# A gated linear recurrence in a hybrid encoder layer: halo units handled as one chunk of 512 tokens, and z blocks issued three units ahead

## The edit

Halo units no longer reset the scan every 64 tokens: one scan runs over all 512, the decay is taken to the end of the halo in a single exponential (forward with the last column as bias), the kv product of the four 128-token tiles is summed in one PSUM region, and one copy puts it into the state. The first two gate steps of a halo unit write the Y1 buffer rather than X. For all units, z runs three units ahead rather than two, and its block stands just before the kv matmuls rather than first in the step. Counts of semaphores change accordingly (vs(n) counts state steps: one for a halo unit, four for a local one).

```diff
+def vs(n):
+    return 3 * loc(n - 1) + n if n > 0 else 0
...
@@ kvmat
                 for m in range(4):
                     c = slice(m * 128, m * 128 + 128)
+                    if not local:
+                        ins = e.matmul(bkv(n)[:, 0:128], lhsT=KET[n % 2][:, c], rhs=VH[:, (g % 5) * 4 + m, h * 128:(h + 1) * 128],
+                                       start=(m == 0), stop=(m == 3))
+                        continue
@@ TensorE order
-            for n in range(-2, 20):
+            zblk(0)
+            vblk(0)
+            vblk(1)
+            zblk(1)
+            vblk(2)
+            vblk(3)
+            zblk(2)
+            for n in range(0, 20):
                 z, o = n + 2, n - 1
-                zblk(z)
-                if n >= 0:
-                    tmat(n)
-                    vblk(4 + n)
-                else:
-                    vblk(2 * n + 4)
-                    vblk(2 * n + 5)
+                tmat(n)
+                vblk(4 + n)
                 if o >= 0 and unit(o)[3]:
                     omat(o)
                 if z < 20 and unit(z)[3]:
                     qhblk(z)
-                if n >= 0:
-                    kvmat(n)
+                zblk(n + 3)
+                kvmat(n)
 
             for n in range(20, 41):
-                z, o, k = n + 2, n - 1, n - 29
+                o, k = n - 1, n - 29
                 bo = 20 <= o < 40 and unit(o)[3]
-                if z < 40:
-                    zblk(z)
                 if n < 40:
                     tmat(n)
                 if o < 40 and unit(o)[3]:
                     omat(o)
                 if bo:
                     ghblk(o)
+                if n + 3 < 40:
+                    zblk(n + 3)
                 if n < 40:
                     kvmat(n)
@@ fgate
                 x = X[z % 2][:, 1:513]
+                w = x if local else Y1[z % 2][:, :]
                 e.wait_ge(S["pz"], z + 1)
-                if z >= 2:
+                if local:
                     e.wait_ge(S["vke"], z - 1)
-                e.activation(out=x, in_=BZ, func=AF.Exp, scale=-1.0, bias=dc(D_NZ + 4 * d + h)).then_inc(S["ae"], 1)
+                elif z >= 2:
+                    e.wait_ge(S["akx"], z - 1)
+                    if loc(z - 2) > 0:
+                        e.wait_ge(S["vqe"], loc(z - 2))
+                e.activation(out=w, in_=BZ, func=AF.Exp, scale=-1.0, bias=dc(D_NZ + 4 * d + h)).then_inc(S["ae"], 1)
...
+                if not local and z >= 2:
+                    e.wait_ge(S["vke"], z - 1)
+                e.activation(out=SIG[z % 2][:, :], in_=w, func=AF.Exp, scale=-1.0).then_inc(S["asg"], 1)
@@ decay
+                if not local:
+                    e.wait_ge(S["vsc"], u + 1)
+                    if d == 0:
+                        e.activation(out=X[u % 2][:, 1:513], in_=y[:, :], func=AF.Exp, scale=-1.0, bias=y[:, 511:512]).then_inc(S["akx"], 1)
+                    else:
+                        e.activation(out=X[u % 2][:, 1:513], in_=y[:, :], func=AF.Exp).then_inc(S["akx"], 1)
+                    return
@@ scan
+                if not local:
+                    one = dc(D_ONE).broadcast_to([128, 512])
+                    if d == 0:
+                        e.tensor_tensor_scan(out=y[:, :], data0=one, data1=x[:, 1:513], initial=0.0, op0=ALU.mult, op1=ALU.add).then_inc(S["vsc"], 1)
+                    else:
+                        e.tensor_tensor_scan(out=y[:, :], data0=x[:, 0:512], data1=one, initial=0.0, op0=ALU.add, op1=ALU.mult).then_inc(S["vsc"], 1)
+                    return
@@ state
+                if not local:
+                    e.tensor_copy(out=YC[:, h, :], in_=bkv(n)[:, 0:128]).then_inc(S["vst"], 1)
+                    return
```

More of the change, by code:

```diff
@@ L460, in kvmat @@
                 if n > 0:
-                    e.wait_ge(S["vst"], 4 * n)
+                    e.wait_ge(S["vst"], vs(n))
                 for m in range(4):
                     c = slice(m * 128, m * 128 + 128)
+                    if not local:
+                        ins = e.matmul(bkv(n)[:, 0:128], lhsT=KET[n % 2][:, c], rhs=VH[:, (g % 5) * 4 + m, h * 128:(h + 1) * 128],
+                                       start=(m == 0), stop=(m == 3))
+                        continue
                     ins = e.matmul(bkv(n)[:, c], lhsT=KET[n % 2][:, c], rhs=VH[:, (g % 5) * 4 + m, h * 128:(h + 1) * 128], start=True, stop=True)
@@ L492, in ytile @@
                     e.wait_ge(S["wo1"], 16)
-                    e.wait_ge(S["vst"], 80)
+                    e.wait_ge(S["vst"], vs(20))
                 e.wait_ge(S["voh"], 4 * (k // 4 + 1))
@@ L539, in _ @@
             ypart(12, (7,))
-            e.wait_ge(S["vst"], 160)
+            e.wait_ge(S["vst"], vs(40))
             e.wait_ge(S["vo"], 16)
@@ L631, in fgate @@
                 x = X[z % 2][:, 1:513]
+                w = x if local else Y1[z % 2][:, :]
                 e.wait_ge(S["pz"], z + 1)
-                if z >= 2:
+                if local:
                     e.wait_ge(S["vke"], z - 1)
-                e.activation(out=x, in_=BZ, func=AF.Exp, scale=-1.0, bias=dc(D_NZ + 4 * d + h)).then_inc(S["ae"], 1)
+                elif z >= 2:
[3 more added lines that the diff above has]
+                e.activation(out=w, in_=BZ, func=AF.Exp, scale=-1.0, bias=dc(D_NZ + 4 * d + h)).then_inc(S["ae"], 1)
                 e.wait_ge(S["ae"], z + 1)
-                e.activation(out=x, in_=x, func=AF.Ln, bias=dc(D_ONE)).then_inc(S["al1"], 1)
+                e.activation(out=w, in_=w, func=AF.Ln, bias=dc(D_ONE)).then_inc(S["al1"], 1)
                 e.wait_ge(S["al1"], z + 1)
-                e.activation(out=SIG[z % 2][:, :], in_=x, func=AF.Exp, scale=-1.0).then_inc(S["asg"], 1)
+                if not local and z >= 2:
+                    e.wait_ge(S["vke"], z - 1)
+                e.activation(out=SIG[z % 2][:, :], in_=w, func=AF.Exp, scale=-1.0).then_inc(S["asg"], 1)
                 e.wait_ge(S["asg"], z + 1)
@@ L650, in decay @@
                 d, g, h, local = unit(u)
[L651 to L660, removed]
+                y = Y1[u % 2]
+                if not local:
[5 more added lines that the diff above has]
+                    return
+                e.wait_ge(S["vsu"], loc(u))
+                e.activation(out=X[u % 2][:, 1:513], in_=y[:, :], func=AF.Exp, scale=-1.0 if d == 0 else 1.0).then_inc(S["akx"], 1)
+                e.wait_ge(S["akx"], u + 1)
+                e.activation(out=y[:, :], in_=y[:, :], func=AF.Exp, scale=1.0 if d == 0 else -1.0).then_inc(S["aqx"], 1)
+                e.wait_ge(S["vps"], loc(u))
+                if loc(u - 2) > 0:
+                    e.wait_ge(S["vst"], vs(u - 1))
+                    e.wait_ge(S["gs"], 2 * loc(u - 2))
                 e.activation(out=CM[u % 2][:, :], in_=PSM[u % 2][:, :], func=AF.Exp).then_inc(S["acm"], 1)
@@ L892, in _ @@
                 for h in range(4):
-                    c = 0 if d == 0 else 40
+                    c = 8 if d == 0 else 32
                     ins = e.memset(TOT[d][h][:, c:c + 1], 0.0)
@@ L930, in scan @@
                 t1 = t1.rearrange("p (m a) -> p m a", a=2)[:, :, 0:1].broadcast_to([128, 4, 64])
-                e.wait_ge(S["vto"], n + 1)
+                e.wait_ge(S["vto"], loc(n))
                 e.tensor_tensor(out=half, in0=half, in1=t1, op=ALU.subtract).then_inc(S["vsu"], 1)
                 pr = (tt[:, c:c + 8] if d == 0 else tt[:, c + 1:c + 9]).rearrange("p (m a) -> p m a", a=2)
-                if n >= 2:
-                    e.wait_ge(S["acm"], n - 1)
+                if loc(n - 2) > 0:
+                    e.wait_ge(S["acm"], loc(n - 2))
                 e.tensor_tensor(out=PSM[n % 2][:, :], in0=pr[:, :, 0], in1=pr[:, :, 1], op=ALU.add).then_inc(S["vps"], 1)
@@ L974, in state @@
                 e.wait_ge(S["pKV"], n + 1)
-                e.wait_ge(S["acm"], n + 1)
+                if local:
+                    e.wait_ge(S["acm"], loc(n))
                 if n > 0 and loc(n - 1) > 0:
                     e.wait_ge(S["gs"], 2 * loc(n - 1))
+                if not local:
+                    e.tensor_copy(out=YC[:, h, :], in_=bkv(n)[:, 0:128]).then_inc(S["vst"], 1)
+                    return
                 for i in range(4):
@@ L983, in state @@
                     dst = YC[:, h, :] if i == 3 else YR[:, m if d == 0 else m - 1, :]
[L984 to L989, removed]
+                    e.wait_ge(S["vst"], vs(n) + i if i > 0 else vs(n - 3))
+                    if i == 3:
                         e.wait_ge(S["gs"], 2 * (loc(n) - 1) + 1)
@@ L1173, in carry @@
                 m0 = 0 if d == 0 else 3
-                e.wait_ge(S["vst"], 4 * (n - 4) + 4)
+                e.wait_ge(S["vst"], vs(n - 3))
                 e.tensor_scalar(out=S16[n % 2][:, m0 * 128:m0 * 128 + 128], in0=YC[:, h, :], scalar1=CM[n % 2][:, m0:m0 + 1],
@@ L1179, in between @@
                 m1 = 1 - unit(n)[0]
-                e.wait_ge(S["vst"], 4 * n + 3)
+                e.wait_ge(S["vst"], vs(n) + 3)
```

## The program it belongs to

```python
f = lb + (1 - lb) * sigmoid(z);  log_f = log(f);  k = 1 - f
def step(S, inp):                      # one chunk of 64 tokens
    b = cumsum(log_f, time); b_last = b[-1]
    o_inter = (q * exp(b)) @ S
    a = q_t . exp(b_t - b_s) . k_s     for s <= t
    S = exp(b_last) * S + (k * exp(b_last - b)).T @ v
    return S, o_inter + a @ v
o_h = o_fwd + o_bwd                    # one scan in each direction
o_h = o_h * rsqrt(mean(o_h**2) + eps) * gain * silu(g_h)
y = concat(o_a, o_h) @ w_out + b_out;  out = LayerNorm(alpha * x + y)
```

## Baseline

| what | value |
|---|---|
| time, median of 3 runs | 622.66 us (621.34 to 624.02) |
| profiled execution: its own time, its span | 621.57 us, 620.0 us |
| PE busy | 501.6 us (81%) |
| DVE busy | 442.9 us (71%) |
| ACT busy | 399.6 us (64%) |
| POOL busy | 147.2 us (24%) |
| chain that ended last | PE 42%, ACT 18%, DVE 14%, issue 13%, DMA 9% |
| first gate step (L635), 40 times: idle of ACT before it | 67.3 us, of which 51.7 ended by PE's z block |
| granted TensorE clock, 390 to 405 us | 0.61 |

### One profiled run, no edit

One profiled execution on the slowest core, in us unless ns is written; L12 is line 12 of the kernel. 1 busy time (PEld: TensorE's weight loads), 2 busy tenths in 40 slices (PEclk: granted clock), 3 DMA queues, 4 the chain that ended last, 5 costly groups with the idle time before them and its releaser, 6 DMA issues.

```text
span 620.0 us, 11842 instructions; the slowest of 8 cores (613.2 to 620.0 us)
## 1 busy us (share of the span) xinstructions
PE 501.6 (81%) x3488; PEld 239.4 (39%) x3488; DVE 442.9 (71%) x821; ACT 399.6 (64%) x662; POOL 147.2 (24%) x143
## 2 busy tenths in 40 slices
PE   0699959998998787899999984577788998887890
PEld 0244524544544433344444442233333334333330
DVE  1144547886888746687888885467878988989674
ACT  2254346665767746678887876458858878885542
POOL 5020300010000110012111121020113546547576
PEclk9999988998999979999999998668889999999996
DMA  8999963095135560000000006300040221231324
GB/s 131 175 193 170 211 129 119 2 189 127 62 119 126 99 110 2 1 2 2 2 1 2 1 2 147 57 2 2 1 137 1 103 103 70 101 104 69 126 113 170
DMA packets 16382, 50.81 MB, mean 82 GB/s; under 512 B 1824, under 2 KB 7392, under 8 KB 14784
## 3 DMA queue, kind: packets, MB, share of 16 engines
q0 software_dynamic: 7824, 19.14, 19.5%
q1 hardware_dynamic: 8496, 30.91, 15.3%
HBM read 56.86 MB, written 8.39 MB: 105 GB/s over the span
## 4 chain that ended last, share of the span: by engine, by line
PE 42%; ACT 18%; DVE 14%; issue 13%; DMA 9%; POOL 2%; DVEq 1%; ACTq 1%; POOLq 0%; SPq 0%
PE pr L243 17%; PE ps L243 11%; DMA stg<-tab 5%; PE pv L482 5%; DMA xt<-xG 3%; ACT x L637 3%; ACT x L635 3%; ACT sig L639 2%; DVE y L917 2%; ACT px L601 2%; ACT x L641 2%; DVE ke L944 2%; PE pv L322 2%; PE pv L472 1%; DVE p L846 1%
## 5 line engine op out<-in xcount | busy, mean ns | idle before, releaser
L243 PE MATMUL ps<-xt,w 128*128 128x512 bf16 x576 | 149.7, 407 | 0.0
L243 PE MATMUL pr<-xt,w 128*128 128x512 bf16 x384 | 94.0, 391 | 0.0
L243 PEld LDWEIGHTS ps<-xt,w 128*128 128x128 bf16 x576 | 57.2, 103 | 64.9 <-issue 17.1
L1181 POOL TENSOR_TENSOR s<-yr,cm 128x384 bf16<-128x384 f32 x32 | 26.4, 826 | 196.5 <-DVE yr L991 196.5
L635 ACT ACTIVATE x<-ps,der 128x512 f32<-128x512 f32 x40 | 27.5, 687 | 67.3 <-PE ps L243 51.7
L601 ACT ACTIVATE px<-ps 128x928 f32<-128x928 f32 (+1 forms) x48 | 46.0, 958 | 12.4 <-PE ps L297 12.3
L243 PE MATMUL pr<-w,xs 128*128 128x512 bf16 x160 | 37.2, 389 | 20.4 <-DMA w<-w_in 18.0
L243 PEld LDWEIGHTS pr<-xt,w 128*128 128x128 bf16 x384 | 35.0, 100 | 42.3 <-issue 6.4
L243 PE MATMUL pr<-w,xt 128*128 128x512 bf16 x192 | 45.8, 383 | 0.6 <-DVE vh L905 0.5
L917 DVE TENSOR_TENSOR_SCAN y<-m,x 128x512 f32<-128x512 bf16 x20 | 24.5, 1225 | 24.6 <-ACT x L641 24.6
L1175 POOL TENSOR_SCALAR s<-yc,cm 128x128 bf16<-128x128 f32 x32 | 24.4, 761 | 64.5 <-ACT cm L661 64.5
(11 more groups left out here) (127 smaller groups left out, 1007.7 us busy)
## 6 DMA issues: line engine op xcount, KB each, us to landing
stg<-tab SPq DMA_DIRECT2D x12, 896.0 KB, 5.5
lnb<-xN SPq DMA_DIRECT2D x16, 512.0 KB, 3.5
out<-lnb SPq DMA_DIRECT2D x15, 512.0 KB, 2.7
w<-w_in POOLq DMA_DIRECT2D x5, 1024.0 KB, 11.3
xt<-xG POOLq DMA_DIRECT2D x4, 1024.0 KB, 29.7
w<-w_in POOLq DMA_DIRECT2D x3, 768.0 KB, 57.7
xt<-xE POOLq DMA_DIRECT2D x4, 512.0 KB, 8.7
w<-w_out POOLq DMA_DIRECT2D x2, 1024.0 KB, 12.8
```

What stands on the lines that cost most here:

```text
L243: ins = e.matmul(out, lhsT=lhs(k), rhs=rhs(k), start=(k == 0), stop=(k == 7))
L1181: e.tensor_tensor(out=S16[n % 2][:, m1 * 128:m1 * 128 + 384].rearrange("p (m c) -> p m c", m=3), in0=YR[:, :, :], in1=CM[n % 2][:, m1:m1 + ...
```

## Measured

Run time went down by 1.1%.

The changed kernel takes 615.53 us (median of 4 runs, 614.75 to 616.16) against 622.03 us of the kernel before on the same chip: a ratio of 0.989, 95% interval 0.9863 to 0.9917. It is faster by some 6.5 us, not by the 23.5 us that were forecast, and lies outside the forecast range of 590 to 611 us.

What follows compares the result with a forecast made beforehand. The bound was taken to differ by stage: a ScalarE-TensorE circle through z in the backward halo, buffer waits forward, PE or VectorE nearly full elsewhere. 13 + 5 + 0.5 + 5, some 23.5 us off 622.7, gave 599 us, range 590 to 611.

Steps and rivals of the forecast that it cites:

- The circle in the backward halo opens: Backward halo: z issued before kv opens the 8.1 us circle of exponential, ket, kv and z; about 13 us off.
- The forward halo: Forward halo, units 6.7 us apart: early gate steps in the other buffer let two overlap; about 5 us off four units.
- Forward local units: Forward local stretch: PE is busy 14.35 of 15 us and leaves no room; 0 to 1 us off.
- The steps between the halo and the first output tile: Backward local units before output tiles: no separate term; only the next two or three after the halo put at 6 to 6.5 us.
- The forecast's own way to end slower: Some 30 local units: z ahead of kv delays the state chain by a third of 1.74 us each; near 628 us.
- The stage with output tiles: Where output tiles run: of the 8% VectorE leaves free over some 92 us, about 5 us come off.
- the circle through z: Where output tiles run: the same circle as in the backward halo exists, with VectorE busy 13.72 of 15 us.
- Its work there is unchanged: Where output tiles run: VectorE, busy 13.72 of 15 us, keeps the same work after the change.
- The last 70 us stay as they are: End of the kernel: the 70 us after the last z do not change.

## Afterwards

### Why the prediction was wrong

The direction was right, the size was not: 23.5 us were forecast, 6.5 us measured. **The main cause of the shortfall is z's new place (ahead of the kv matmuls) in the five steps from unit 25 on, where it stands inside a circle that the forecast did not price; the second is the stage with output tiles, where another circle held the step.** With z left in mid-step (ahead of kv) up to step 24 and put behind the sum of squares from step 25 on, and nothing else altered, the kernel took 607.26 us, 0.9739 of the kernel before, against 0.989 for the change as made. Those five steps took 48.6 us in it, 49.5 before and 56.9 in the changed kernel. Stretches are told from "ket" to "ket", the ScalarE copy of the transposed keys that comes once in each of the 40 units.

- *The circle in the backward halo opens: 13 us.* Measured 12.8 us (46.8 to 34.0 from ket 19 to ket 25). Right, and it needs both halves of the change: the halo work alone left 46.4 us, the order of z alone 37.5 us.
- *The forward halo: 5 us.* Measured 3.5 us. The mechanism, a buffer that the key product frees late, was half of the truth: with the halo work alone, early gate steps in the other buffer and all, ket 0 to 2 took 12.4 us on five cores and 14.0 to 14.1 on three (13.7 before); with the order of z alone it stayed at 13.7; with both it is 10.2. The term was sized too large by 1.5 us.
- *Forward local units: 0 to 1 us.* Measured a loss of 0.4 us; TensorE is full there (14.31 of 15 us). Right in kind.
- *The steps between the halo and the first output tile.* They stood in the sum with no term: this is the step that failed. The forecast looked for what z waits for and not for what waits behind z. In local units the output matmuls, the gate block (for the output gate), kv and the sum of squares form a circle with ScalarE, VectorE and GpSimd, once per step. Before, z (1.89 us in such a step) ran while that circle was away from TensorE. In mid-step it makes one piece of 16 matmuls with the gate block, 4.75 to 6.19 us, while TensorE idles 2.7 us elsewhere in the step. TensorE's granted clock fell in this stretch from 0.90 to 0.82 of full speed, between its levels of 1.2 and 2.4 GHz; with z behind the sum of squares it was 0.89. The loss is 7.4 us. Much of it came by way of the clock: the five pieces took 26.4 us together, while such a piece takes 3.62 us in the next stage at a clock of 1.00. By these rows an estimate of the circle at full clock is 9.6 us (10.73 - 4.75 + 3.62), against 9.35 before. The forecast's own way to end slower named the mechanism, but spread it thinly over 30 units; it struck in five. (Its sum does not come out either: 30 times a third of 1.74 us is 17.4 us, which against the 18 us of the halos gives some 622 us and not 628.)
- *The stage with output tiles: 5 us, from VectorE's remaining 8%.* Measured nothing (99.6 us before, 100.5 after, ket 30 to ket 39). The step that failed here is that the circle through z sets the beat and that VectorE's free time could be had by opening it. VectorE's waits for the scores fell from 4.6 us over seven steps to 1.0 us, so VectorE hardly waits for TensorE any more; but the steps only went from 11.7 to 11.6 us, as a circle of VectorE and GpSimd had been that long before (see below the list). VectorE came to its output product earlier, while GpSimd was in the middle of a LayerNorm add, and the product took 1.74 us instead of 0.85 to 1.24. "Its work there is unchanged" failed with it: the instructions are the same, their length is not. With that add cut to 16 columns in the changed kernel (its result is then incomplete) the product took 0.74 us and the steps 10.5 us instead of 11.6. Moving the product away from the add only made the scan long in its place, 1.95 us, and left the steps at 11.4 to 11.6.
- *The last 70 us stay as they are.* From ket 39 to the end 52.3 and 53.0 us. Right.

The circle in the stage with output tiles shows in the kernel before:

```profile
500.01 2.37 POOL L1196 TENSOR_TENSOR lnb<-lnb,lnp 128x1024 f32<-128x1024 f32 x1
...
502.52 2.36 POOL L1207 TENSOR_TENSOR lnb<-lnb,lnp 128x1024 f32<-128x1024 f32 x1
...
504.19 1.24 DVE L1021 SCALAR_TENSOR_TENSOR oh<-o,cst,ge 128x512 bf16<-128x512 f32 x1
...
511.57 2.37 POOL L1196 TENSOR_TENSOR lnb<-lnb,lnp 128x1024 f32<-128x1024 f32 x1
```

GpSimd's LayerNorm product and add end at 504.88. VectorE's output product ends 0.55 us later, and it does so in every such step of both kernels, wherever it started. Then come the scan, the products and the state steps on VectorE with hardly a gap, GpSimd's carried states, and GpSimd's next LayerNorm product at 511.57: 11.56 us round. In the changed kernel the same way round takes 11.58 us (493.85 to 505.43). An earlier start of the output product is thus only a longer output product, and the 0.1 us a step that was won from ket 30 to 37 is what lay between the beat before and this circle. In the kernel with z behind the sum of squares from step 25 on, the product grows from 0.97 to 1.75 us over the steps of this stage, and GpSimd's beat stays at 11.56 to 11.59 us throughout. With the add cut (0.22 us instead of 2.36) this way round is some 2 us shorter, and the steps come down to VectorE's own work, 10.5 us.

Sum of the table: 0.9 lost at the start, 3.5 won, 0.4 lost, 12.8 won, 7.4 lost, 0.9 lost, 0.7 lost, which makes 5.9 us between the two profiled spans, with rounding.

What stays open: how the 7.4 us would divide between z's own time and the clock, as no run holds the clock still, and why the last two steps with a unit in them, ket 37 to 39, take 19.4 us instead of 17.7. The first of the five steps, 12.1 us from ket to ket, is long in part because ket stands later in the step from there on: the circle itself took 10.99 us.

### What to carry to other kernels

When a block is moved ahead in an engine's queue to open one circle, list per stage every circle that passes through that engine, and put the block in a gap of the one that sets the beat. The right place may differ by stage: in mid-step it was worth 12.8 us in the halo stretch together with the shorter halo work, and it cost 7.4 us in the next, where a place a few instructions later cost nothing. Two parts of a change that each leave the time within 0.2% alone (622.19 and 622.13 us) can be worth over 1% together, so a change is not to be judged by its parts. Before a circle is opened, look for another of nearly the same length: in the stage with output tiles the steps of 11.7 us had one of 11.6 behind them. And a "full" engine's busy time is not a fixed amount of work: look at the length of the same instruction at different times.

### What the runs showed of the hardware

Three VectorE instructions with two operands in SBUF, the output product, the addlog and the scan, were long when they started while a GpSimd instruction was running, and the extra time shows as busy time, not as a wait. The output product took 0.74 us alone; beside GpSimd's add 0.85, 0.95, 1.24 and 1.74 us for overlaps of 0.30, 0.40, 0.69 and 1.19 us, each time the overlap plus 0.55. The addlog went from 0.69 to 1.08 us at an overlap of 0.54, the scan from 1.22 to 1.95 at 0.87. It wasn't so each time: beside GpSimd's small product with 0.42 us left the scan took 1.27 us. The bn_stats instructions, with one operand, took 1.28 us for the pair beside the same add and without it, and the residual sum, which reads PSUM besides, 1.22 us beside GpSimd's multiply. The other way round, GpSimd's small product (the first 128 columns of the carried states) took 0.60 us alone and 1.04 us when the VectorE instruction was still running.

The Trainium skill, page "SBUF — State Buffer", section "Who interferes with whom", says that a VectorE instruction with two SBUF inputs contends with a GpSimd instruction that reads SBUF, and one with at most one SBUF input, outside the 2-port perf modes, does not. This case's traces agree, with the lengths given above.
